# Two products instead of four run k-outermost behind the second trunk norm, and the recurrence's increments and inner outputs issued in the middle of products

### What is the reference?

```python
# x (B,T,1024) for a prompt of 1024 tokens and 8 samples of 8 tokens, 2 layers
for l in range(DEPTH):
    mod = (jax.nn.silu(c) @ ada_w[l] + ada_b[l])[:, None, :]
    sh1, sc1, g1, sh2, sc2, g2 = jnp.split(mod, 6, axis=-1)
    h = rms_norm(x, norm_g[l, 0]) * (1 + sc1) + sh1
    m = even_mixer(...) if l % 2 == 0 else odd_mixer(...)
    x = x + g1 * rms_norm(m, norm_g[l, 1])
    h = rms_norm(x, norm_g[l, 2]) * (1 + sc2) + sh2
    x = x + g2 * rms_norm(mlp(h, mlp_w1[l], mlp_w2[l]), norm_g[l, 3])

def hgrn2(q, f_logit, val, lb, S0):      # in even_mixer, beside stick-breaking attention
    ...
    def step(S, inp):
        qc, kc, lfc, vc = inp
        b = jnp.cumsum(lfc, axis=2)
        o_inter = jnp.einsum('bhtk,bhkv->bhtv', qc * jnp.exp(b), S)
        diff = jnp.where(causal[:, :, None], b[:, :, :, None, :] - b[:, :, None, :, :], -jnp.inf)
        a = jnp.einsum('bhtk,bhtsk,bhsk->bhts', qc, jnp.exp(diff), kc)   # "pairs"
        o = o_inter + jnp.einsum('bhts,bhsv->bhtv', a, vc)               # a @ v: "inner outputs"
        S_new = jnp.exp(b_last[:, :, 0, :])[..., None] * S + jnp.einsum(
            'bhsk,bhsv->bhkv', kc * jnp.exp(b_last - b), vc)             # "increments"
        return S_new, o

def odd_mixer(h, w_in, w_out, ...):
    u, a, gt = jnp.split(h @ w_in, [MIX_HALF, MIX_HALF + CONV_CH], axis=-1)
    pool_out = ...                       # window means of u, a product by group
    glu = a * jax.nn.sigmoid(gt)
    cv = ...                             # depthwise convolution of glu over 31 tokens, + conv_b
    conv_out = jax.nn.silu(layer_norm(cv))
    return concat(pool_out, conv_out) @ w_out
```

### Which lines change?

The increments of the recurrence are issued after the first half of the jobs 10, 11 and 12 behind `is`, not after the jobs 8 and 9. VectorE takes them up after it has kept levels 2, 3 and 4, not before level 1. The inner outputs of two heads are issued in the middle of job 17, those of the other two behind it, not all four behind job 16. Every product of the even layer's first part is therefore issued in two halves. In the trunks, the width of the k-outermost group becomes a property of the place: still four behind the first norm, two behind the second.

```diff
--- before.py
+++ after.py
@@ -521,6 +521,8 @@
                     pe.wait_ge(s_ev, n - BANKS + 1)
                 if t in ("is+", "vs+"):
 
+                    if part[0]:
+                        return
                     pe.wait_ge(s_ev, number[t[:-1], 0] + 1)
                     rows = ITS if t == "is+" else core.VTS
                     pe.matmul(bank, cols(core, "sel", QUAD - TQ, QUAD), rows[:, :], start=True, stop=True).then_inc(s_mm, 1)
@@ -584,18 +586,19 @@
                                   start=True, stop=True)
                 m.then_inc(s_ds, 1)
 
-            def inner_outputs():
+            def inner_outputs(some):
                 pe.wait_ge(s_A, LEVELS)
                 pe.wait_ge(s_QE, 1)
                 pe.wait_ge(s_S0, 16)
-                for h in range(HGH):
+                for h in some:
                     to = PS[:, PAIRS + h // 2, (h % 2) * W:(h % 2 + 1) * W]
                     v = slice(h * P, (h + 1) * P)
                     pe.matmul(to[:, 0:HALO], IN[:, 0, v], A[:, h, 0:HALO], start=True, stop=True)
                     pe.matmul(to[:, HALO:PW], IN[:, 1, v], A[:, h, HALO:PW], start=True, stop=True)
                     pe.matmul(to[:, PW:W], ITS[0:TQ, v], A[0:TQ, h, PW:W], start=True, stop=False)
                     m = pe.matmul(to[:, PW:W], S0[:, h], QE[:, h, PW:W], start=False, stop=True)
-                m.then_inc(s_oi, 1)
+                if some[-1] == HGH - 1:
+                    m.then_inc(s_oi, 1)
 
             def recurrence(t):
 
@@ -605,15 +608,17 @@
                     turn_keys(1)
                 if t == 6:
                     turn_keys(2)
-                if t == 8:
-                    increments(0)
-                    increments(1)
-                if t == 9:
-                    increments(2)
                 if 8 <= t <= 14:
                     pairs(t - 7)
-                if t == 16:
-                    inner_outputs()
+                if t == 17:
+                    inner_outputs(range(HGH // 2, HGH))
+
+            def amid(t):
+
+                if 10 <= t <= 12:
+                    increments(t - 10)
+                if t == 17:
+                    inner_outputs(range(HGH // 2))
 
             held = {}
 
@@ -626,7 +631,9 @@
             for n in range(LATE):
                 for l, chunk in ADA_BEFORE.get(JOBS[n], ()):
                     ada[l].product(pe, ada[l].chunks.index(chunk))
-                job(n, weights_for(n))
+                job(n, weights_for(n), range(KT // 2))
+                amid(n - T0)
+                job(n, weights_for(n), range(KT // 2, KT))
                 if last_job[weight_of(JOBS[n])] == n:
                     core.stream.finish(weight_of(JOBS[n]))
                 if JOBS[n] == ("q", 1):
@@ -1136,14 +1143,14 @@
             scaled(1)
             scaled(2)
             keep(0)
-            for c in range(3):
-                increment(c)
             for l in range(1, LEVELS):
                 if l + 2 < LEVELS:
                     diff(l + 2)
                 keep(l)
                 if l + 2 < LEVELS:
                     scaled(l + 2)
+                if 2 <= l <= 4:
+                    increment(l - 2)
             ada[0].finish(dve, mine)
             ada[1].clear(dve)
             ada[1].finish(dve, mine)
@@ -1362,7 +1369,7 @@
     rows = lambda r, n: r[:, :].unsqueeze(1).to_broadcast([P, n, N])
     SQUARES, XY, YY = range(3)
     SUM, CROSS, OWN_SQ = 4, 5, 0
-    FIRST_JOBS = {8: 0, 8 + FT + KT: 1}
+    FIRST_JOBS = {8: (0, BANKS), 8 + FT + KT: (1, PAIR)}
     parts = ((0, 0, NP), (1, NP, N))
     pairs_of_tiles = [slice(u, u + PAIR) for u in range(0, KT, PAIR)]
     norms = 1 if last else 2
@@ -1411,16 +1418,16 @@
                     .get(t, ("odd_in", t))
             return core.stream.take(pe, held[t])
 
-        def after_norm(n, j):
+        def after_norm(n, j, width):
 
             product_squares(j)
             cross_sums(j)
             for g in range(len(ada.chunks)):
                 if g // 2 == j:
                     ada.product(pe, g)
-            first = JOBS[n:n + BANKS]
+            first = JOBS[n:n + width]
             w = [weights_of(t, u) for t, u in first]
-            pe.wait_ge(s_ev, n)
+            pe.wait_ge(s_ev, n - BANKS + width)
             for k in range(KT):
                 pe.wait_ge((s_h_act, s_h_dve)[k % 2][j], k // 2 + 1)
                 for i, (t, u) in enumerate(first):
@@ -1437,10 +1444,9 @@
                 ada.turn(pe)
 
         for n, (t, u) in enumerate(JOBS):
-            start = max((at for at in FIRST_JOBS if at <= n), default=-BANKS)
-            if n == start:
-                after_norm(n, FIRST_JOBS[n])
-            if n < start + BANKS:
+            if n in FIRST_JOBS:
+                after_norm(n, *FIRST_JOBS[n])
+            if any(at <= n < at + width for at, (_, width) in FIRST_JOBS.items()):
                 continue
             w = weights_of(t, u)
             if n >= BANKS:
```

### Where does the old version spend its time?

The page is one execution under the profiler, slowest core; times in us unless marked ns, Lnnn a source line. Parts: engine busy times, 40 slices in busy tenths (PEclk is TensorE's granted clock), DMA queues, the critical chain, the costliest instruction groups (busy, mean ns, idle before and its releaser), DMA issues. The chain is left out here.

```text
span 874.7 us, 11246 instructions; the slowest of 8 cores (860.0 to 874.7 us)
## 1 busy us (share of the span) xinstructions
PE 813.7 (93%) x4680; PEld 607.4 (69%) x4680; DVE 268.5 (31%) x661; ACT 221.8 (25%) x525; POOL 27.0 (3%) x46
## 2 busy tenths in 40 slices
PE   3599998999999999999997899999998969999996
PEld 2175555665336645555583689999997968899996
DVE  1168302330001242343355271111114785411001
ACT  2055210210002444234345232220002216311000
POOL 0000000000003000000011000000000130000000
PEclk9689998998999999999998999999999989999998
DMA  8996572627567600000212399765666367999740
GB/s 261 319 332 235 193 288 98 227 84 250 219 246 233 219 1 0 1 1 0 97 31 79 91 314 336 260 264 205 250 222 230 155 33 266 287 337 345 289 187 25
DMA packets 19202, 164.23 MB, mean 188 GB/s; under 512 B 5576, under 2 KB 7368, under 8 KB 9680
## 3 DMA queue, kind: packets, MB, share of 16 engines
q1 hardware_dynamic: 16864, 158.88, 53.1%
q0 software_dynamic: 1280, 4.20, 1.6%
q10 hardware_dynamic: 1008, 0.44, 0.4%
HBM read 161.69 MB, written 1.82 MB: 187 GB/s over the span
## 5 line engine op out<-in xcount | busy, mean ns | idle before, releaser
L540 PE MATMUL PS<-weights,even_h_old 128*128 128x512 f32 x288 | 129.3, 595 | 0.0
L540 PEld LDWEIGHTS PS<-weights,even_h_old 128*128 128x128 f32 x288 | 53.9, 191 | 66.7 <-issue 66.7
L1460 PE MATMUL PS<-trunks_hidden,weights 128*128 128x166 f32 (+1 forms) x768 | 99.7, 291 | 0.0
L1460 PEld LDWEIGHTS PS<-trunks_hidden,weights 128*128 128x128 f32 x768 | 99.1, 190 | 0.0
L1460 PE MATMUL PS<-trunks_h,weights 128*128 128x166 f32 (+1 forms) x736 | 97.6, 293 | 0.0
L1460 PEld LDWEIGHTS PS<-trunks_h,weights 128*128 128x128 f32 x736 | 96.4, 190 | 0.0
L231 PE MATMUL PS<-weights,c_silu 128*24 128x512 f32 x352 | 49.7, 689 | 13.7 <-DMA weights<-in_ada 13.7
L542 PE MATMUL PS<-even_h_new,weights 128*128 128x166 f32 (+1 forms) x320 | 60.2, 349 | 2.1 <-ACT even_h_new L827 2.1
L542 PEld LDWEIGHTS PS<-even_h_new,weights 128*128 128x128 f32 x320 | 53.2, 196 | 10.8 <-issue 5.6
L1622 DVE TENSOR_TENSOR trunks_hidden<-trunks_hidden 128x166 f32<-128x166 f32 (+1 forms) x64 | 20.1, 316 | 105.8 <-ACT trunks_hidden L1524 105.8
L1177 DVE TENSOR_TENSOR even_z_then_w<-PS,even_biases 128x474 f32<-128x474 f32 (+1 forms) x24 | 14.3, 597 | 111.9 <-PE PS L654 108.9
(11 more groups left out here) (298 smaller groups left out, 975.9 us busy)
## 6 DMA issues: line engine op xcount, KB each, us to landing
weights<-in_w SPq DMA_DIRECT2D x24, 2048.0 KB, 9.6
weights<-in_ada SPq DMA_DIRECT2D x22, 2048.0 KB, 9.2
weights<-in_even_in SPq DMA_DIRECT2D x9, 2048.0 KB, 11.0
trunks_weights_more<-in_w SPq DMA_DIRECT2D x8, 2048.0 KB, 9.3
weights<-in_even_out SPq DMA_DIRECT2D x2, 2048.0 KB, 8.7
trunks_weights_more<-in_ada SPq DMA_DIRECT2D x2, 2048.0 KB, 13.9
weights<-in_odd_in SPq DMA_DIRECT2D x2, 2048.0 KB, 9.6
weights<-in_odd_out SPq DMA_DIRECT2D x2, 2048.0 KB, 9.6
```

The lines of the kernel that those rows point to most:

```text
L540: m = pe.matmul(bank, a(k), w[:, k * HALF:(k + 1) * HALF], start=(k == 0), stop=(k == KT - 1))
L1460: m = pe.matmul(PS[:, n % BANKS, 0:N], a, b, start=(k == 0), stop=(k == len(pairs) - 1))
```

### How fast was the old version?

| what | value |
|---|---|
| median of 3 runs (lowest to highest) | 896.39 us (877.2 to 897.28) |
| the profiled execution, its own time | 876.53 us |
| its span, slowest core | 874.7 us |
| spans of the 8 cores | 860.0 to 874.7 us |
| TensorE matmul busy | 813.7 us (93%) |
| VectorE busy | 268.5 us (31%) |
| ScalarE busy | 221.8 us (25%) |
| GpSimd busy | 27.0 us (3%) |
| mean granted TensorE clock, slowest core | 0.962 |

### Did it help?

Faster: a run takes 1.1% less time than it did.

| what | before | after |
|---|---|---|
| times | 874.34 and 877.20 us | 865.45, 865.55 and 867.02 us |
| ratio to before, 95% interval | | 0.9889 [0.9844, 0.9934] |
| spans of the 8 cores in the profiled execution | 860.0 to 874.7 us | 853.3 to 863.7 us |
| mean granted clock, slowest core | 0.962 | 0.970 |

The kernel is 1.1% faster, about 9.7 us.

What follows compares the result with a forecast made beforehand. The prediction took TensorE to bound the kernel almost everywhere. About 6 us from the recurrence and 3.5 to 4 us from the convolution, together 9.5 us off the fastest run's 877.2 us, gave 867.5 us, range 861 to 888 us.

Steps and rivals of the forecast that it cites:

- the two terms: Recurrence: about 6 us from a removed TensorE wait and its half clock; convolution stage: 3.5 to 4 us.
- Step 1: Recurrence: with the increments moved behind VectorE's second keep, TensorE's wait of 3.12 us goes, the whole 3.1 us off.
- Step 2: Recurrence: clock of 0.50 for 4 us and 0.75 for 4 us behind the wait, 3 us lost, mostly comes back.
- Step 3: Recurrence: removed wait and regained clock sum to about 6 us; cutting a product in half adds no instruction.
- Step 4: Convolution stage: with two products outermost, VectorE's chain of gated tiles starts 3.5 us earlier, even with some half clock.
- Step 5: Convolution stage: a little comes back where GpSimd slows VectorE less; with the earlier start, 3.5 to 4 us.
- Step 6: Whole kernel: recurrence and convolution gains together take 9.5 us off 877.2 us, forecast as 867.5 us.
- The way to be slower: Pauses between h tiles hold the clock down through the convolution, recurrence half clock only moves: 882 us; over 2% slower 0.04.

### Why was the prediction right, and which terms were off?

The forecast was 867.5 us (range 861 to 888), 9.5 us less than before, with 0.89 on a change within 2%. The kernel takes 866.28 us in the median of four runs, and its ratio to the kernel before is 0.9889 [0.9844, 0.9934], about 9.7 us less. (9.5 off the 877.2 us that were taken as the base is 867.7; the 0.2 us changes nothing.) Both places and both signs were as forecast; the sizes of the two terms were not, and that the total came so close is in part luck.

**The main cause.** Two waits of TensorE went, and the clock that each had cost came back. In the convolution stage, from the first product behind the second norm to the upper trunk, the mean over the eight cores fell from 57.6 to 51.0 us: TensorE's wait there for VectorE's gated tiles fell from 8.1 to 0.9 us. In the recurrence, from the eighth modulation product to the first attention scores, it fell from 169.5 to 164.4 us: a wait of 3.1 us for VectorE went, and with it the 6.8 us of half clock behind it. With either part alone the kernel was faster by 0.78% (two products outermost instead of four, ratio 0.9922) and 0.6% (increments and inner outputs moved, ratio 0.994), each with its own stage shortened and the other's as before. So they are separate gains.

**Step 1, the increments held up VectorE and with it TensorE's next pairs, for 3.12 us: right.** With the increments moved, all eight cores lost this wait of 3.1 us.

**Step 2, the half clock behind the wait comes back: right.** All eight cores had 6.8 us at a granted clock of 0.50 beginning at 139 to 143 us, and none after. Such a piece costs 3.4 us; the forecast had 3, as it took two windows of 4 us and left out what lay before them. With the increments moved but issued behind the products, so that increments, pairs and modulation products stood back to back, the half clock stayed away too. It had followed the wait, and the placing in the middle of products had no part in it. The Trainium skill ("TensorE: Matmul & The Clock Gate", "What's actually happening") has the throttled state as the default, which activity releases; at this place the trace agrees, with 1.00 before the wait of 3.1 us and 0.50 behind it.

**Step 3, the recurrence gives about 6 us: 5.1 us, with two things left out.** The half clock fell by 4.7 us of lost time in this stretch, not 3: 3.4 for the piece behind the wait, and the rest because a second piece went with it. Within the inner outputs or up to 0.7 us behind them (from 202.5 to 205.6 us), six of eight cores had another 3.4 or 6.8 us of half clock. There the placing in the middle did matter. With the inner outputs issued as one run, of 4.7 us at full clock, six of eight cores had 6.8 us of half clock there; split in two around half a product, none had it at the inner outputs (two cores had 3.4 us some 7 us before them, beginning in the wait for weights that is told next). On the other side, TensorE reached a modulation product near 195 us before its weights, and waited 0.7 to 3.0 us, 2.0 in the mean. So 3.1 and 4.7 less 2.0 makes 5.8, and 0.7 us is missing. Most of that is a price of the new order, which the forecast put at nothing because cutting a product adds no instruction: without its waits and its half clock the stretch is 161.3 us long before and 161.9 us in all three kernels with small matmuls in the middle of products, 161.7 us where they stand behind them. What in the order costs it stays open. The forecast named neither the second piece nor the weights; that they nearly cancelled is luck.

**Step 4, the first gated tile comes 3.5 us earlier: right.** It came 12.2 us behind the first product in the mean of the cores before, and 8.7 us after. Part of the 3.5 us is clock: where no half clock fell into the outermost products, it was 11.0 us before and 8.3 us after, 2.7 us less. Two readings of the trace were slightly off, and nothing hung on them: the pairs of h tiles stood 1.3 to 1.7 us apart and not 1.4, and the last h tile of ScalarE began at 675.1 us, as the row that starts at 674.68 holds two. The pauses between h tiles did not keep the clock down longer: on core 7 the first eviction behind the two products began 6.2 us behind their start, where 6.6 had been forecast for their end, and a half clock of 3.4 us fell into them as it had into the four.

**Step 5, GpSimd gives back a little: the term that was mis-sized.** It was worth as much as the earlier start. Beside GpSimd's window sums VectorE's second convolution took 13.2 us, on every core; alone it took 9.4. That convolution stood on the path to TensorE's. In the changed kernel GpSimd's first operation stood for 5.7 us until it was over, and GpSimd ran beside the third convolution instead (12.8 us, not 9.4), most of which lies under TensorE's own convolution of 9 to 11 us. With four products outermost and GpSimd merely held until the gated tiles were out, VectorE took 9.4 us again and TensorE's convolution started 3.8 us earlier. So 3.5 from the earlier start and 3.8 from GpSimd is 7.3, where the stretch to TensorE's convolution lost 7.1. From TensorE's convolution to the means the half clock that went (2.2 us) less a new wait of 1.0 us for GpSimd's last pooled tile brought 1.0 us more. Behind that 1.4 us went back: 0.5 in a new wait for VectorE's third convolution, 0.9 in half clock. The stage gave 6.6 us and not 3.5 to 4.

The Trainium skill ("SBUF — State Buffer", "SBUF: two separate sides") says that VectorE and GpSimd share a port pair under an exclusive lock, which whoever starts first holds for its instruction while the other blocks, and that a VectorE operation with two SBUF inputs takes part in this. The trace agrees that the two hold each other up: beside an active GpSimd, operations of VectorE with two such inputs took 0.61 to 0.65 us and not 0.38. Not so the length: by that rule a GpSimd operation of 0.61 us that comes in the middle of a chain waits for one operation of 0.39 us, and it stood for 5.73 us, until the chain was over. Why it found no gap in that chain is argued only: VectorE's operations took 0.39 us and started 0.30 us apart, so they overlap.

**Step 6, why the total still fitted.** The two stages gave 11.7 us in the mean of the cores, 2.2 more than forecast. The rest of the profiled execution was about 3.1 us longer in sum, 1.3 at the start and 1.6 around attention, where half clock falls at other places from core to core in every kernel. With the recurrence changed alone the start took 118.3 us, as before, so the 1.3 us is no price of the change. For the stretch around attention that isn't settled: the two kernels with the old recurrence lost 3.6 and 2.8 us to half clock in it and the four with the new one 4.9 to 6.4 us, in one profile each, though their waits there are alike. The mean span of the cores fell by 8.6 us and the longest by 11.0; the ratio of the timed runs stands between. Over all the timed runs that count, the mean span of the cores was 867.5 us before (ten runs) and 856.4 us after (three runs, taken at another time), 11.1 us less, and 4.5 and 6.5 us less with the recurrence or the two products outermost alone. So the two gains add, and nearly all of what the stages gave arrives in the mean; the time is that of the slowest core.

**The way to be slower did not happen.** Half clock through the convolution stage was the strongest rival. It fell, from 5.1 us of lost time in the stage to 1.9, and the half clock of the recurrence did not move to a later product: that stretch lost 5.1 us before and 0.4 after.

### What carries over to other kernels?

Ask of a wait on the bounding engine what clock follows it: here 3.1 us of waiting cost another 3.4 in half clock, and removing a wait paid for both. When a chain of VectorE operations starts earlier, look at what GpSimd runs beside it: moving the overlap from an operation on the path to one off it gained 3.8 us, as much as the earlier start itself. An engine that gets ahead meets its next transfer sooner; allow for it when you add up the gain of a removed wait.

### What did the runs show of the hardware that was not expected?

- A GpSimd operation that took 0.61 us otherwise stood for 5.7 us behind a closely issued chain of VectorE operations with two inputs, on all eight cores. Where GpSimd was at work within 0.4 us of such a convolution's start, its operations took 0.2 to 0.66 us each, and VectorE's convolution stretched from 9.4 to between 12.8 and 13.2 us. In all six kernels it went with where in the chain GpSimd's first operation arrived which of the two suffered; no run moves that place alone.
- TensorE's clock fell without any wait in a run of matmuls of 8, 30 and 128 columns: 4.7 us (at full clock) of inner outputs back to back brought 3.4 to 6.8 us at 1.2 GHz on six of eight cores, with the engine busy throughout. The same matmuls in two runs with half a product of 512 columns between them brought none.
